# A weight chunk's low part computed by four GpSimd instructions of 256 columns in place of one of 1024

## Chip, cores and metric
The kernel runs on one core of a Trainium2 chip. The metric is the device time of one execution in microseconds, the median over runs. Before the change it is 3107.26 us, median of 3 runs from 3105.87 to 3110.26.

## The reference, cut to what matters
One inference step of a two-layer encoder over 640 tokens (512 of a new stream, 128 of eight running ones), model width 1024, all in float32:

```
x = LN(a*x + 0.5 * FFN1(x))        # SwiGLU, hidden width 2816
x = LN(a*x + Mixer(x))             # layer 0: GLA (4 heads), layer 1: gated DeltaNet, GDN (8 key, 16 value heads)
x = LN(a*x + 0.5 * FFN2(x))
```

Each mixer is a projection of x, a recurrence evaluated in chunks of tokens (in GDN with a triangular solve), a norm, a gate and an output projection. Outputs are the new x and the new states of the mixers.

## The kernel before, in words
Float32 accuracy comes from splitting each operand of a large product into a high part that TensorE takes directly (`fp32r`) and a low part, the remainder. A product is then three matmuls: high by high, high by low, low by high.

**Weights as a stream.** All large weights lie in HBM as 368 chunks of 128 x 1024 in the order of their use. A chunk T passes four queues. SP loads it into `raw[:, T % 2]` (line 313). ACT rounds it into `wh`, the high part (line 292), once TensorE is done with chunk T-2, whose buffer it takes. POOL computes `wl = raw - wh` (line 320, in `pool_supply`) when the high part is there, and its signal `lo_ready` releases two things: TensorE's tile T (in `pe_tile` line 257, in `pe_tile_parts` line 766) and SP's load of chunk T+2 (line 312). There are two buffers each of `raw`, `wh` and `wl`, so a chunk is converted while TensorE works on the chunk before. A full tile is 48 matmuls of 320 columns (8 blocks of rows, 3 products, 2 halves of the tokens); in the second and third down projection of an FFN it is 42.

**Which chunks line 320 serves.** 312 of 368. The other 56, at the end of each phase and the first four of the next, go through `pool_chunk` (line 717) with the same subtraction in one instruction; between them `pool_ln` computes the low part of x in pieces of 320 columns (line 727).

**The rest of the order.** The program is a row of phases, `PLAN`: FFN, GLA, FFN, FFN, GDN, FFN. Each engine has its own program in that order and waits on semaphores. In FFN phases DVE multiplies gate and up parts and splits the product: a cast to `hh` (line 394) and a subtraction `hl = hid - hh` (line 396), both operands of which lie in SBUF. In GLA and GDN the tiles of the projection (line 773) are laid in pieces between the small matmuls of the recurrence (`parts(...)` in GDN), and DVE does the recurrence's elementwise work: in GLA, per head, `tensor_scalar` twice (line 1214), a product (line 1217), two sums (line 1221) and the normed output (line 1230); in GDN, per key head, the convolution (a scaling, line 1818, then three `scalar_tensor_tensor`, line 1821, and small copies, lines 1810, 1827, 1828) and the loop over token tiles, `key_ends` (line 1997, two instructions) then `less_old` (line 2006), which TensorE's line 1572 waits for, then the state update (line 2059).

At the start of the program DVE splits x itself, eight casts (line 2141) and eight subtractions (line 2143), while the first two weight chunks are converted.

Of the kernel before, what the change touches and what calls it, by code (L numbers as in the profile page):

```python
# [20 lines left out]
F32 = mybir.dt.float32  # L21
F32R = mybir.dt.float32r
U32 = mybir.dt.uint32
ALU = mybir.AluOpType
# [3 lines left out]
D = 1024  # L28
# [80 lines left out]
def build(nc, wstream, x_in, consts, ln_cols, w_a1, w_a2, b_a, norm_cols, w_ab, a_dt, conv_w, hist_in,  # L109
          gla_s, gdn_s, y_out, gla_p_out, gdn_p_out, hist_out, gla_s_out, gdn_s_out):  # L110
    with ExitStack() as ctx:
        def sb(name, shape, dt=F32):
            return ctx.enter_context(nc.sbuf_tensor(name, shape, dt))
# [7 lines left out]
        raw = sb("raw", [P, 2, D])  # L121
        wh = sb("wh", [P, 2, D], F32R)
        wl = sb("wl", [P, 2, D], F32R)
# [55 lines left out]
        def tile(b, per, i, j):  # L179
            return b + per * i + j if isinstance(i, int) else Tile(b, per, i, j)  # L180
# [10 lines left out]
        lo_ready = Signal("chunk_lo_ready")  # L191
# [102 lines left out]
        def loop(eng, n, body, peel=0):  # L294

            for i in range(peel):
                body(i)
            with eng.Fori(peel, n) as i:
                body(i)
# [15 lines left out]
        def pool_supply(pool, first, end):  # L315
            def body(i):
                for par in range(2):
                    T = tile(first, 2, i, par)
                    pool.wait_ge(hi_ready.sem, hi_ready.at(T))
                    pool.tensor_tensor(wl[:, par, :], raw[:, par, :], wh[:, par, :].bitcast(F32),  # L320
                                              ALU.subtract)\
                       .then_inc(lo_ready.sem, lo_ready.by)
            loop(pool, (end - first) // 2, body)


# [1948 lines left out]
```

## Time and profile before
| what | value |
|---|---|
| median of 3 runs | 3107.26 us |
| profiled execution, own time | 3106.18 us |
| its span | 3104.3 us |
| granted TensorE clock, mean | 0.987 |
| PE busy | 2989.6 us, 96% of the span |
| DVE busy | 1283.1 us, 41% |
| ACT busy | 981.1 us, 32% |
| POOL busy | 995.3 us, 32% |

The span is the part of the execution between the first and the last instruction that the profiler records. An engine's idle time costs only where the chain of waits runs through it; a busy engine is busy also while an instruction of it is held up. In the timeline views a row is a start, a duration, the engine, the line of the source, the operation, what is written from what, and in brackets the engine's idle time before and what ended it.

### The profile page before, as it was taken

To read this page: it belongs to the slowest core of one execution; us is meant where nothing else is said; L and a number is where in the kernel's file an instruction comes from. 1 tells how busy PE (TensorE), PEld (TensorE's weight loads), DVE (VectorE), ACT (ScalarE), POOL (GpSimd) and SP (SyncE) were. 2 spreads that over 40 slices of the span, in tenths; PEclk is the share of its full clock that TensorE was granted. 3 is DMA by queue.
4 is the path that set the end of the run, shared out by engine and by line. 5 is a ranking of instruction groups with operands and counts; after the bars stand their busy time and mean duration, and the time that the engine had idled before them with its cause. 6 is when DMAs were issued, how large, how long until landed. Compare 5 with 4: busy or idle time off the path is not lost.

```text
span 3104.3 us, 60404 instructions
## 1 busy us (share of the span) xinstructions
PE 2989.6 (96%) x25186; PEld 2848.3 (92%) x25186; DVE 1283.1 (41%) x2012; ACT 981.1 (32%) x1849; POOL 995.3 (32%) x452
## 2 busy tenths in 40 slices
PE   8999999999999999999999989999999979999997
PEld 8999997887999999999999988888988869999997
DVE  3222233334621212532222567777376756212135
ACT  2111126333411111421111365454344444111113
POOL 3333343221433333443333431112221105333332
PEclk9999999999999999999999989999999989999999
DMA  4222221222222222222222212211221112222222
GB/s 136 75 75 75 82 89 55 70 84 70 84 68 75 75 82 75 75 75 75 75 82 75 82 35 71 70 66 56 77 71 65 57 40 87 70 76 75 84 75 84
DMA packets 63469, 230.56 MB, mean 74 GB/s; under 512 B 8385, under 2 KB 12353, under 8 KB 59906
## 3 DMA queue, kind: packets, MB, share of 16 engines
q1 hardware_dynamic: 58050, 200.27, 20.0%
q10 hardware_dynamic: 5184, 26.74, 2.4%
q8 instruction: 199, 3.26, 0.4%
q14 instruction: 36, 0.29, 0.0%
HBM read 209.76 MB, written 17.22 MB: 73 GB/s over the span
## 4 chain that ended last, share of the span: by engine, by line
PE 83%; DVE 9%; issue 4%; ACT 4%; POOL 0%; DVEq 0%; ACTq 0%; POOLq 0%
PE gem L264 56%; PE gem L773 11%; PE gem L471 4%; PE msc L1485 1%; PE msc L1493 1%; DVE work L1821 1%; PE msc L758 1%; DVE work L637 1%; PE msc L1572 1%; DVE msc L654 1%; DVE work L1997 1%; PE msc L1013 1%; PE gem L821 1%; DVE work L2033 1%; PE msc L1021 1%
## 5 line engine op out<-in xcount | busy, mean ns | idle before, releaser
L320 POOL TENSOR_TENSOR wl<-raw,wh 128x1024 fp32r<-128x1024 f32 x312 | 781.5, 2505 | 1868.6 <-ACT wh L292 1851.8
L292 ACT CAST wh<-raw 128x1024 fp32r<-128x1024 f32 x302 | 317.0, 1050 | 1357.5 <-PE gem L264 1337.2
L264 PE MATMUL gem<-xh,wh 128*128 128x320 f32 x2592 | 590.8, 309 | 0.3 <-POOL wl L320 0.3
L264 PE MATMUL gem<-xh,wl 128*128 128x320 f32 x2592 | 590.5, 309 | 0.0
L264 PE MATMUL gem<-xl,wh 128*128 128x320 f32 x2592 | 590.4, 309 | 0.0
L264 PEld LDWEIGHTS gem<-xh,wh 128*128 128x128 f32 x2592 | 433.2, 188 | 0.5 <-issue 0.5
L264 PEld LDWEIGHTS gem<-xl,wh 128*128 128x128 f32 x2592 | 433.5, 188 | 0.0
L264 PEld LDWEIGHTS gem<-xh,wl 128*128 128x128 f32 x2592 | 433.2, 188 | 0.0
L391 DVE TENSOR_TENSOR work<-work,gem 128x640 f32<-128x640 f32 x85 | 69.8, 821 | 848.2 <-PE gem L264 819.2
L773 PE MATMUL gem<-xh,wh 128*128 128x320 f32 x1056 | 272.1, 339 | 9.3 <-DVE xh L2141 9.3
L264 PE MATMUL gem<-hh,wh 128*128 128x320 f32 x1216 | 277.4, 309 | 1.2 <-DVE hl L1252 1.2
L264 PE MATMUL gem<-hl,wh 128*128 128x320 f32 x1216 | 277.0, 309 | 0.0
L264 PE MATMUL gem<-hh,wl 128*128 128x320 f32 x1216 | 277.0, 309 | 0.0
L396 DVE TENSOR_TENSOR hl<-work,hh 128x640 f32 (+1 forms) x88 | 243.1, 2763 | 10.2
L773 PE MATMUL gem<-xl,wh 128*128 128x320 f32 x1056 | 243.0, 311 | 0.2 <-issue 0.2
L773 PE MATMUL gem<-xh,wl 128*128 128x320 f32 x1056 | 242.7, 311 | 0.0
L446 DVE SCALAR_TENSOR_TENSOR x<-x,gem 128x640 f32 x72 | 59.1, 821 | 387.4 <-PE gem L264 387.4
L264 PEld LDWEIGHTS gem<-hh,wh 128*128 128x128 f32 x1216 | 203.1, 188 | 1.7 <-issue 1.7
L264 PEld LDWEIGHTS gem<-hl,wh 128*128 128x128 f32 x1216 | 203.4, 188 | 0.0
L264 PEld LDWEIGHTS gem<-hh,wl 128*128 128x128 f32 x1216 | 203.2, 188 | 0.0
L773 PEld LDWEIGHTS gem<-xh,wh 128*128 128x128 f32 x1056 | 171.6, 191 | 31.5 <-issue 16.6
L773 PEld LDWEIGHTS gem<-xh,wl 128*128 128x128 f32 x1056 | 179.2, 191 | 0.0
(321 smaller groups left out, 4108.5 us busy)
## 6 DMA issues: line engine op xcount, KB each, us to landing
raw<-wstream SPq DMA_DIRECT2D x368, 512.0 KB, 3.4
work<-gdn_s ACTq DMA_DIRECT2D x8, 1024.0 KB, 4.9
gdn_s_out<-work ACTq DMA_DIRECT2D x8, 1024.0 KB, 5.5
work<-gla_s ACTq DMA_DIRECT2D x4, 1024.0 KB, 5.5
gla_s_out<-work ACTq DMA_DIRECT2D x4, 1024.0 KB, 3.9
x<-x_in SPq DMA_DIRECT2D x2, 1280.0 KB, 8.0
y_out<-x SPq DMA_DIRECT2D x16, 160.0 KB, 1.8
gdn_p_out<-work ACTq DMA_DIRECT2D x8, 128.0 KB, 5.8
```

The lines of the kernel that those rows point to most:

```text
L264: mm = pe.matmul(gem[:, par, s, 0:HALF], w, r[:, k, s * HALF:(s + 1) * HALF], start=(k == 0 and n == 0), stop=(k == kts - 1 and n == 2))
L292: act.copy(wh[:, par, :], raw[:, par, :]).then_inc(hi_ready.sem, hi_ready.by)
L320: pool.tensor_tensor(wl[:, par, :], raw[:, par, :], wh[:, par, :].bitcast(F32), ALU.subtract)\
L391: dve.tensor_tensor(halves(hid), halves(gate), tile_slot(T, 1), ALU.mult)\
L396: dve.tensor_tensor(hl[:, i, :], hid, hh[:, i, :].bitcast(F32), ALU.subtract)\
L446: dve.scalar_tensor_tensor(out=halves(xt), in0=halves(xt), scalar=scale, in1=slot(par), op0=ALU.mult, op1=ALU.add).then_inc(evacuated[par] ...
L471: mm = pe.matmul(gem[:, j % 2, j // 2, 0:HALF], w, r[:, k, in_half(s)], start=(k == 0 and n == 0), stop=(k == kts - 1 and n == 2))
L637: dve.scalar_tensor_tensor(out=centre[s][:, a:e, :], in0=mean_bank(s).unsqueeze(1).broadcast_to([P, e - a, HALF]), scalar=-1.0 / D, in1=x[ ...
L654: dve.reciprocal(rstd_bank(s), spread[:, s, :]).then_inc(rstd_ready.sem, rstd_ready.by)
L758: mm = pe.transpose(out[:, col(t)], src[:, col(t)], ident)
L773: mm = pe.matmul(gem[:, par, s, 0:HALF], w, r[:, k, s * HALF:(s + 1) * HALF], start=(k == 0 and n == 0), stop=(k == KT - 1 and n == 2))
L821: pe.matmul(bank(j, s), w[:, k, :], xh[:, k, in_half(s)], start=k == 0 and n == 0, stop=False)
```

## The change
In `pool_supply`, line 320, the one subtraction over 1024 columns becomes four over 256 columns each, issued one behind the other without a wait between them. Only the fourth carries the signal `lo_ready`. The amount of data, the buffers and all waits stay. `pool_chunk` (line 717) and `pool_ln` (line 727) stay as they are.

```diff
                     pool.wait_ge(hi_ready.sem, hi_ready.at(T))
-                    pool.tensor_tensor(wl[:, par, :], raw[:, par, :], wh[:, par, :].bitcast(F32),
-                                              ALU.subtract)\
-                       .then_inc(lo_ready.sem, lo_ready.by)
+                    for n in range(4):
+                        q = slice(n * D // 4, (n + 1) * D // 4)
+                        ins = pool.tensor_tensor(wl[:, par, q], raw[:, par, q], wh[:, par, q].bitcast(F32),
+                                                 ALU.subtract)
+                    ins.then_inc(lo_ready.sem, lo_ready.by)
```

## Rows read from the trace of the kernel before

**Rows 1.** The page: busy time by engine, and the chain's shares.

```profile
PE 2989.6 (96%) x25186; PEld 2848.3 (92%) x25186; DVE 1283.1 (41%) x2012; ACT 981.1 (32%) x1849; POOL 995.3 (32%) x452
...
PE 83%; DVE 9%; issue 4%; ACT 4%; POOL 0%; DVEq 0%; ACTq 0%; POOLq 0%
```

**Rows 2.** Tile wl: durations min/median/max in ns, then who waited (us, times).

```profile
L320 POOL TENSOR_TENSOR wl<-raw,wh x312: 2337/2411/3028, 5.4 to 3035.8; 128x1024 fp32r<-128x1024 f32 x156
...
  PEld gem L773: 8.2, 1
...
  PE gem L264: 0.3, 1
```

**Rows 3.** The page's groups: count, busy us, mean ns, idle before.

```profile
L292 ACT CAST wh<-raw 128x1024 fp32r<-128x1024 f32 x302 | 317.0, 1050 | 1357.5 <-PE gem L264 1337.2
```

**Rows 4.** PE's waits over the whole span: total us, times, longest.

```profile
PE msc L1572 <- DVE work L2006: 9.5, 14, 1.0
...
PE msc L1053 <- DVE work L1230: 7.3, 4, 4.6
```

**Rows 5.** Timeline, first FFN, POOL: a 42-matmul down tile; the last chunks.

```profile
301.01 2.41 POOL L320 TENSOR_TENSOR wl<-raw,wh 128x1024 fp32r<-128x1024 f32 x1 [3.76 <-ACT wh L292]
...
430.37 2.68 POOL L320 TENSOR_TENSOR wl<-raw,wh 128x1024 fp32r<-128x1024 f32 x1 [4.50 <-ACT wh L292]
433.01 2.99 POOL L717 TENSOR_TENSOR xl<-raw,xh 128x1024 fp32r<-128x1024 f32 x1
```

**Rows 6.** Timeline, DVE's line 396: beside POOL's rows 5, and by itself.

```profile
430.92 2.82 DVE L396 TENSOR_TENSOR hl<-work,hh 128x640 f32 x1
...
868.79 0.83 DVE L396 TENSOR_TENSOR hl<-work,hh 128x640 fp32r<-128x640 f32 x1
```

**Rows 7.** Timeline, POOL's 320-column instructions in a row, and DVE beside them.

```profile
479.24 3.05 POOL L727 TENSOR_TENSOR xl<-x,xh 128x320 fp32r<-128x320 f32 x3
...
499.80 2.52 POOL L727 TENSOR_TENSOR xl<-x,xh 128x320 fp32r<-128x320 f32 x3
...
479.41 1.05 DVE L625 TENSOR_TENSOR work<-work,x 128x320 f32<-128x320 f32 x1
```

**Rows 8.** Timeline, one GDN head: DVE, POOL, ACT and PE.

```profile
2058.96 0.47 DVE L1997 TENSOR_SCALAR work<-work,gq 128x128 f32<-128x128 f32 x2
...
2064.80 2.37 POOL L320 TENSOR_TENSOR wl<-raw,wh 128x1024 fp32r<-128x1024 f32 x1 [16.54 <-ACT wh L292]
...
2065.21 2.23 DVE L1997 TENSOR_SCALAR work<-work,gq 128x128 f32<-128x128 f32 x2
2066.19 0.63 ACT L1757 ACTIVATE work<-msc,gq 128x128 f32<-128x128 f32 x2 [0.67 <-PE msc L1554]
2067.37 0.59 DVE L2006 SCALAR_TENSOR_TENSOR work<-msc,gq,work 128x128 f32<-128x128 f32 x2
...
2068.02 0.71 PE L1572 MATMUL msc<-work 128*128 128x128 f32 x4 [0.99 <-DVE work L2006]
...
2070.65 0.61 DVE L2059 SCALAR_TENSOR_TENSOR work<-work,gq,msc 128x128 f32<-128x128 f32 x2 [0.92 <-PE msc L1584]
```

**Rows 9.** Timeline, one GLA head: DVE, POOL and PE.

```profile
590.18 2.81 DVE L1214 TENSOR_SCALAR work<-work,cs 128x256 f32<-128x256 f32 x2 [3.76 <-PE msc L1036]
590.43 2.41 POOL L320 TENSOR_TENSOR wl<-raw,wh 128x1024 fp32r<-128x1024 f32 x1 [7.91 <-ACT wh L292]
...
592.91 2.28 DVE L1217 TENSOR_TENSOR work<-work 128x2048 f32<-128x2048 f32 x1
...
599.78 0.44 PE L1053 MATMUL msc<-cs,work 128*128 128x128 f32 x2 [0.91 <-DVE work L1230]
```

**Rows 10.** Timeline: the start (DVE, PE), and the first convolution of GDN.

```profile
10.11 2.65 DVE L2141 CAST xh<-x 128x640 fp32r<-128x640 f32 x1
...
27.69 0.53 PE L264 MATMUL gem<-xh,wh 128*128 128x320 f32 x2 [0.28 <-POOL wl L320]
...
1802.68 4.82 DVE L1821 SCALAR_TENSOR_TENSOR work<-work,convw 128x664 f32<-128x664 f32 x3
```

## The prediction, on record before the run

> **What bounds the kernel now.** I read the busy times first, then the chain, then who waits for `wl`, then PE's waits, and last the timeline where POOL and DVE work at the same time. TensorE is busy 2989.6 of 3104.3 us and holds 83% of the chain; POOL is busy a third of the time and holds 0% of it [rows 1]. So 114.7 us is all the idle time that TensorE has, and nothing done to POOL can win more. POOL itself is waited for only twice: 8.2 us at the very first tile, where the program starts and everything is still being loaded, and 0.3 us at one tile after it [rows 2]. A longer POOL instruction would therefore cost nearly nothing. But DVE holds 9% of the chain, and DVE is held up by POOL. Line 396 takes 0.83 us by itself and 2.82 us when it comes 0.55 us after a chunk's subtraction has begun: it ends at 433.74, 0.69 us after POOL's end at 433.05 [rows 5, 6]. DVE had to wait until POOL's whole instruction was over. The change cuts that instruction into four, so the question is where such a wait ends in an idle TensorE, and whether DVE gets in between two quarters.
>
> **Does DVE get in between?** Two places of the trace say yes. At 433.01 the next POOL instruction follows the last without a pause, and it takes 2.99 us where 2.41 is usual [rows 2, 5]: the extra 0.58 us is line 396, which waited and went first. And three 320-column instructions in a row take 3.05 us at 479.24 against 2.52 us at 499.80; beside the first three a DVE subtraction of 0.5 us waited, took 1.05 us in all, and was done at 480.46, well before POOL's third [rows 7]. The 0.53 us that POOL lost is that instruction. So I reckon with strict turns: a quarter of POOL, one contending DVE instruction, a quarter, and so on. The Trainium skill speaks against it (GPSIMD Engine Reference, section 2.1, Instruction dispatch): a core of that engine goes on to its share of the next instruction as soon as its share of this one is done, so the four quarters might run as one. In the rows above the instructions followed each other just as closely and DVE still got in, so I keep the rule for a rival.
>
> **The price of a quarter.** Not in the trace. The nearest rows are 2.41 us for 1024 columns and 2.52 / 3 = 0.84 us for 320 in a row [rows 2, 7]. The line through both is (2.41 - 0.84) / 704 = 2.23 ns per column; 256 columns are 0.84 - 64 x 0.00223 = 0.70 us, four are 2.79 us, 0.38 more than now. Lower end: no fixed part at all, 2.41 us, nothing more. Below that nothing is possible to gain, since the same columns are read. Upper end: each quarter as dear as 320 columns, 3.36 us, 0.95 more. I take 0.70, which lies nearest the 320-column row and uses both.
>
> **What it costs where POOL is not contended: nothing.** 312 x 0.38 = 119 us more of POOL's time, hidden behind TensorE's tiles. In the tightest tiles, 42 matmuls, the distance between two chunks is 2.41 + 3.76 = 6.17 us [rows 5]; cast and hand-over take some 1.1 of it (1.05 the cast [rows 3]), POOL 2.41, so a chunk is ready 2.65 us before its tile; 0.38 comes off. Worst is the chunk at 430.37, beside line 396, whose next tiles are the narrow ones: 6.17 - 1.1 - 2.68 = 2.4 us now. There DVE's 0.69 us now falls inside the chunk, after a quarter, and no longer behind it: 2.4 - 0.38 - 0.69 = 1.3 us remain. It would need quarters of over 1.0 us to make TensorE wait. SP's loads, released by the same signal, come up to 1.1 us later and land one or two tiles ahead of need; the six chunks of line 717 that end a phase shift by 0.4 to 1.0 us and have a whole tile to spare. Line 396 gets 1.6 us faster, for nothing: TensorE's waits name it nowhere.
>
> **Where the wait of DVE ends in TensorE: GDN.** Take one head [rows 8]. Line 1997, two instructions, takes 0.47 us alone and 2.23 us beside the chunk at 2064.80; line 2006 follows at 2067.37, and TensorE idles 0.99 us for it. What else line 2006 needs was there at 2066.19, when ACT, which waited for the same products, went on. In turns: quarter to 2065.50, first instruction to 2065.73, quarter to 2066.43, second to 2066.66 in place of 2067.44. That is 0.77 us earlier, and 0.99 - 0.77 = 0.22 us of TensorE's wait is left. Behind it wait two `scalar_tensor_tensor` of the convolution, which now take turns with the last two quarters and end where they ended, near 2069.8; line 2059 after them idles 0.92 us for TensorE today, so the gain passes on. The 14 waits of that place, 9.5 us [rows 4], are seven of about 0.99, each behind such a chunk, and seven of 0.37 without one. 7 x 0.77 = 5.4 us. Bounds: with quarters of 0.84 it is 0.5 each, 3.5; with both instructions let in behind one quarter 0.99 each, 6.9.
>
> **GLA.** Line 1214, two instructions of 0.3 us, waits out the chunk at 590.43 and pushes line 1217 to 592.91. All of it is one thread down to line 1230, for which TensorE idles 0.91 us at 599.78 [rows 9]. In turns: first instruction to 590.46, quarter to 591.16, second to 591.43, quarter to 592.13, then line 1217: 0.78 us earlier, which passes down the thread to TensorE. Of the four waits, 7.3 us [rows 4], three of 0.9 stand behind such a chunk; the fourth of 4.6, in the last head, does not. 3 x 0.8 = 2.4 us; bounds 1.5 (dear quarters) and 3.3 (1.1 each, with a small wait ahead of it).
>
> **The start and other places.** The wait of 0.28 us at 27.69 grows by 0.4, as its chunk is late. The first chunks sit in DVE's row of casts and subtractions of x, without a pause in it: the third cast, 2.65 us now [rows 10], comes earlier, but later ones pay the other quarters, and in the sum four quarters stand in the row in place of one whole, 0.4 us more. Together +0.8. At the first convolution of GDN, 4.82 us for three [rows 10], turns save one quarter or two, but the small copies behind it can pay them back: between -1 and +0.5 us, taken as 0. The like chunk in the other heads ends in waits of DVE for ACT or TensorE.
>
> **The sum.** -5.4 - 2.4 + 0.8 = -7.0 us. The profiled execution took 3106.18 us, 1.9 more than its span, and lies 1.1 below the median of the runs: 3099.2 for a profiled execution, 3100.2 for the median. Its own range, from the bounds (-6.9 - 3.3 + 0.4 - 1 = -10.8 and -3.5 - 1.5 + 1.9 + 0.5 = -2.6, where 1.9 is the start at the dear quarter): 3096 to 3105.
>
> **Rivals.**
> *The relief is used up.* TensorE's next wait grows by what the last one lost: at line 2059 or the next turn of ACT, which idles 0.67 us at 2066.19 and so has little more in hand than the gain. For it: TensorE runs in order, and each head is one long thread between the engines. Against it: the waits behind are of DVE and ACT for TensorE. Half or none of the gain is left: 3103 to 3108, say 3106.
> *Slower: POOL keeps the way through all four quarters.* One mechanism, at lines 1997 and 1214: a wait until POOL's end becomes a wait until the fourth quarter's end, 0.38 us longer, in 7 + 3 heads 3.8 us, at the first convolution 0.4, with the start 0.8: +5.0, so 3112; with quarters of 0.84 the same places pay 0.95 each, 10.5, and the start 1.9: 3120. It decides when the next quarter is in before DVE's waiting instruction. For it: POOL needs no semaphore between quarters, as it did in the rows. Against it: [rows 5, 7]. It is the result that the rule on the cores running ahead would give.
> *More is won.* DVE keeps its turn over two instructions, lines 1997 and 1214 pay a single quarter: -6.9 - 3.3 + 0.4 = -9.8, so 3097; against it, the second instruction of line 1214 let POOL in today [rows 9].
> *The cut does not happen* (the four run as one on POOL's queue): then the count of POOL's instructions stays, and the time; I give this nothing of its own, the diff issues four.
>
> **How the numbers follow.** Forecast 0.55, used up 0.25, slower 0.12, more 0.08. 0.2% of the median, 6.2 us, is what a measurement of this kernel can tell from no change: faster is below 3101.1, slower above 3113.5. Of the forecast's range about three quarters lies below 3101.1: 0.55 x 0.75 + 0.08 = 0.49, a little for the second case: faster 0.50. Of the slower rival half lies above 3113.5, with some of what I haven't seen: 0.09. Same: 0.41. The range takes in the forecast's own, nearly all of the second and third cases and the lower edge of the slower one: 3094 to 3111.
>
> **What would show it.** Line 320 with 1248 instructions of 0.6 to 0.75 us, and longer where DVE has its turn. Line 396 down from 2.82 to some 1.3 us. In GDN, line 1997 beside a chunk at 1.4 to 1.5 us in place of 2.23, and TensorE's wait at line 1572 near 9.5 - 5.4 = 4.1 us; in GLA, line 1053 near 5. POOL waited for by TensorE at no new place. Wrong it would be if line 396 grew past 3 us (POOL keeps the way), if line 1572's wait fell and other waits of TensorE rose by as much (used up), or if tiles of line 264 waited for `wl` (a quarter dearer than 1.0 us).

## Result, and the profile after

The changed kernel takes 3090.53 us (median of 6 runs, 3089.18 to 3097.22) against 3108.45 us (6 runs of the kernel before beside them, 3104.72 to 3114.36). The ratio is 0.9947, interval 0.9937 to 0.9958: 16.5 us faster, between 13.1 and 19.6 (the medians alone lie 17.9 us apart; gains here go by the ratio). Repeated on another chip it was 3088.90 against 3102.93 us, ratio 0.9955 (0.9941 to 0.9969). The forecast of 3100.2 had the direction and the place, and less than half of the gain; 3090.5 lies 3.5 us below the lower end of the range. The profiled execution took 3090.81 us, with a span of 3089.0 us.

In the changed file lines behind 320 stand two later: the split is line 322, and lines 396, 983, 1045, 1053, 1214, 1217, 1397, 1572, 1997 and 2006 are 398, 985, 1047, 1055, 1216, 1219, 1399, 1574, 1999 and 2008.

The page after: busy time by engine, the chain's shares, and the costliest group of POOL.

```profile
PE 2984.2 (97%) x25186; PEld 2843.7 (92%) x25186; DVE 1127.4 (36%) x2012; ACT 981.1 (32%) x1849; POOL 1208.0 (39%) x1388
...
PE 68%; issue 21%; POOL 6%; DVE 3%; ACT 2%; POOLq 0%; ACTq 0%; DVEq 0%
...
L322 POOL TENSOR_TENSOR wl<-raw,wh 128x256 fp32r<-128x256 f32 x1248 | 996.9, 829 | 1642.8 <-ACT wh L292 1631.2
```

POOL has 936 instructions more (1388 against 452) and 213 us more of busy time, DVE 156 us less with the same 2012 instructions [rows 1]: its instructions stand held up for less long. Of the 15.3 us between the two profiled spans, 9.9 are idle time of TensorE (114.7 before, 104.8 after) and 5.4 its busy time, with the same count of matmuls. In the chain DVE falls from 9% to 3%, and POOL, 0% before, has 6%. Neither that share nor the 21% of "issue" (4% before) is time lost, as TensorE is busy for 97% of the span: the chain follows whoever released an instruction last. What TensorE waited for POOL stands in the tile's own view, after:

```profile
L322 POOL TENSOR_TENSOR wl<-raw,wh x1248: 715/740/2785, 5.3 to 3023.5; 128x256 fp32r<-128x256 f32 x179
...
  PEld gem L775: 8.6, 1
  PE gem L264: 0.7, 1
  PE gem L775: 0.5, 1
```

Three single waits. Two are in the first 30 us [rows 2 has both]; the third is a new one, at the end of GDN:

```profile
2546.23 0.53 PE L775 MATMUL gem<-hh,wh 128*128 128x320 f32 x2 [0.51 <-POOL wl L322]
```

The four pieces last 0.4 us longer there than the one, and TensorE's tile is 0.43 us late; 6 us on it has made that good, by a shorter wait at line 264. Next TensorE's waits for DVE at the two places of the forecast, after (us in total, times, longest):

```profile
PE msc L1574 <- DVE work L2008: 2.6, 7, 0.4
...
PE msc L1055 <- DVE work L1232: 4.5, 1, 4.5
```

In GDN seven of the 14 waits are gone altogether, and the seven of 0.37 us that stood beside no chunk remain: 9.5 to 2.6 us, 6.9 less. In GLA the three of 0.9 us are gone and the one in the last head remains: 7.3 to 4.5 [rows 4]. The forecast had 4.1 and about 5.

Timeline after, first FFN, POOL and DVE: a chunk beside line 398, and one by itself.

```profile
401.37 3.69 POOL L322 TENSOR_TENSOR wl<-raw,wh 128x256 fp32r<-128x256 f32 x4 [4.08 <-ACT wh L292]
...
401.91 1.15 DVE L398 TENSOR_TENSOR hl<-work,hh 128x640 f32 x1
...
408.54 2.83 POOL L322 TENSOR_TENSOR wl<-raw,wh 128x256 fp32r<-128x256 f32 x4 [3.48 <-ACT wh L292]
```

Four uncontended quarters take 2.83 us (forecast 2.79). Beside them line 398 takes 1.15 us where it took 2.82 [rows 6], and is over while POOL still works: DVE does get in between two quarters. POOL pays for it with 3.69 us in place of 2.83, and no tile waits.

One GDN head after (POOL, DVE, ACT, PE), instruction by instruction where it counts:

```profile
2055.27 0.73 POOL L322 TENSOR_TENSOR wl<-raw,wh 128x256 fp32r<-128x256 f32 x1 [16.12 <-ACT wh L292]
...
2055.96 1.43 POOL L322 TENSOR_TENSOR wl<-raw,wh 128x256 fp32r<-128x256 f32 x2
...
2055.69 0.40 DVE L1999 TENSOR_SCALAR work<-work,gq 128x128 f32<-128x128 f32 x1
...
2056.01 0.77 DVE L1999 TENSOR_SCALAR work<-work,gq 128x128 f32<-128x128 f32 x1
2056.69 0.60 DVE L2008 SCALAR_TENSOR_TENSOR work<-msc,gq,work 128x128 f32<-128x128 f32 x2
...
2056.66 0.63 ACT L1759 ACTIVATE work<-msc,gq 128x128 f32<-128x128 f32 x2 [0.67 <-PE msc L1556]
...
2057.05 0.46 PE L775 MATMUL gem<-xl,wh 128*128 128x320 f32 x2
2057.34 0.71 PE L1574 MATMUL msc<-work 128*128 128x128 f32 x4
```

The two instructions of line 1999 end at 2056.09 and 2056.78, each 0.09 us behind the end of a quarter (2056.00; and 0.73 behind 2055.96 is 2056.69). Line 2008 starts 1.42 us after the start of the chunk's first quarter; before it was 2067.37 - 2064.80 = 2.57 us after the chunk's start [rows 8]. That is 1.15 us earlier (forecast 0.77). Line 1574 has no wait in brackets any more.

The wait row of before gave 0.99 us for that idle time, yet 1.15 us were won. TensorE's products ahead of it in the kernel before:

```profile
2066.57 0.46 PE L773 MATMUL gem<-xl,wh 128*128 128x320 f32 x2
```

Two such products last 0.46 us together where a single one lasts 0.31, so they start 0.15 us apart and overlap; the next could have started at 2066.57 + 2 x 0.15 = 2066.87, while the row counts idle time from 2067.03. It started at 2068.02: 1.15 us were lost, 0.16 more than the row says.

One GLA head after, POOL and DVE:

```profile
589.44 0.74 POOL L322 TENSOR_TENSOR wl<-raw,wh 128x256 fp32r<-128x256 f32 x1 [7.48 <-ACT wh L292]
...
590.13 0.79 POOL L322 TENSOR_TENSOR wl<-raw,wh 128x256 fp32r<-128x256 f32 x1
...
590.88 2.78 POOL L322 TENSOR_TENSOR wl<-raw,wh 128x256 fp32r<-128x256 f32 x1
...
589.45 0.87 DVE L1216 TENSOR_SCALAR work<-work,cs 128x256 f32<-128x256 f32 x1
...
590.25 2.82 DVE L1219 TENSOR_TENSOR work<-work 128x2048 f32<-128x2048 f32 x1
```

The first instruction of line 1216 is under way before POOL starts; the second waits out one quarter, line 1219 another, and then POOL's third quarter waits out line 1219 (2.78 us; quarters of that length are these three alone, one in each of the first three heads). Line 1219 ends 3.63 us after the chunk's start where line 1217 ended 4.76 after it [rows 9]: 1.13 us earlier (forecast 0.78).

### The profile page after: what moved, and what is told of

The parts are those of the page before. It is cut to its first block, busy times and chain, and to the rows that moved or that the text cites. A ratio compares the mean times of both kernels' runs of the same rounds, so it can differ in the third digit from the quotient of the medians.

```text
span 3089.0 us, 61340 instructions
## 1 busy us (share of the span) xinstructions
PE 2984.2 (97%) x25186; PEld 2843.7 (92%) x25186; DVE 1127.4 (36%) x2012; ACT 981.1 (32%) x1849; POOL 1208.0 (39%) x1388
## 4 chain that ended last, share of the span: by engine, by line
PE 68%; issue 21%; POOL 6%; DVE 3%; ACT 2%; POOLq 0%; ACTq 0%; DVEq 0%
PE gem L264 55%; POOL wl L322 6%; PE gem L775 5%; PE gem L473 4%; DVE work L639 1%; DVE msc L656 1%; PE msc L1015 1%; PE msc L1023 1%; PE msc L823 0%; ACT xh L528 0%; PE gem L823 0%; ACT x L533 0%; DVE work L662 0%; POOL xl L729 0%; DVE x L614 0%
## 5 line engine op out<-in xcount | busy, mean ns | idle before, releaser
L322 POOL TENSOR_TENSOR wl<-raw,wh 128x256 fp32r<-128x256 f32 x1248 | 996.9, 829 | 1642.8 <-ACT wh L292 1631.2
L264 PEld LDWEIGHTS gem<-xl,wh 128*128 128x128 f32 x2592 | 433.3, 188 | 0.0
L775 PEld LDWEIGHTS gem<-xl,wh 128*128 128x128 f32 x1056 | 177.7, 189 | 1.5 <-issue 0.8
```

Of the source, the lines that this page charges most:

```text
L264: mm = pe.matmul(gem[:, par, s, 0:HALF], w, r[:, k, s * HALF:(s + 1) * HALF], start=(k == 0 and n == 0), stop=(k == kts - 1 and n == 2))
L322: ins = pool.tensor_tensor(wl[:, par, q], raw[:, par, q], wh[:, par, q].bitcast(F32), ALU.subtract)
L775: mm = pe.matmul(gem[:, par, s, 0:HALF], w, r[:, k, s * HALF:(s + 1) * HALF], start=(k == 0 and n == 0), stop=(k == KT - 1 and n == 2))
```

## Experiments

All were compared over five rounds with the kernel before on the same chip. "Gain" is (1 - ratio) x 3105, with the interval's ends. The kernels differ in which chunks of `pool_supply` are cut, and into how many pieces; each diff is against the kernel before, and `pieces` replaces the 4 of the loop over n. In e6 to e9 and in e11 the pairs of chunks are written out one by one in place of the loop, and lines stand three later than in the changed kernel (1577, 1058, 988, 1402 for 1574, 1055, 985, 1399).

**By phase.** Three kernels, each with the cut in one mixer or in the FFN phases.

e1_gdn_only:
```diff
-                pool_supply(pool, done, T0 + 2)
+                pool_supply(pool, done, T0 + 2, 4 if ph[0] == "gdn" else 1)
```


> Four instructions for the chunks of the GDN phase alone (54 of 312). Turns (the gain comes where a DVE instruction of the recurrence's thread waits for a chunk): seven waits of TensorE for line 2006 lose 0.99 us each and the total falls by 7 x 1.16 = 8 us. Spread (the gain is a general one of shorter POOL instructions, or the clock's): 54/312 of 16.5 us, 3 us.

3095.26 us (5 runs) against 3105.31 (27), ratio 0.9965 (0.9952 to 0.9979): gain 10.9 us (6.5 to 14.9). Line 1574's wait 2.6 us, line 1055's 7.3.

e2_gla_only:
```diff
-                pool_supply(pool, done, T0 + 2)
+                pool_supply(pool, done, T0 + 2, 4 if ph[0] == "gla" else 1)
```


> Four instructions in the GLA phase alone (22 chunks). Turns: three heads with 1.57 us each, 4.7 us less; TensorE's waits at the line after 1230 fall from 7.3 to 4.5 us. Spread: 22/312 of 16.5 us, 1 us.

3099.89 us (11 runs), ratio 0.9987 (0.9978 to 0.9996): gain 4.0 us (1.2 to 6.8). Line 1055's wait 4.5 us, line 1574's 9.6.

e3_ffn_only:
```diff
-                pool_supply(pool, done, T0 + 2)
+                pool_supply(pool, done, T0 + 2, 4 if ph[0] == "ffn" else 1)
```


> Four instructions in the four FFN phases alone (236 chunks, the start among them). Turns: line 396 falls from 2.8 to 1.15 us in 80 places and nothing comes of it; only the start moves, by -1.3 at the third cast and +0.4 at the tile of 27.69 us: -0.9, within 1 us of before. Spread: 236/312 of 16.5 us, 12 us less.

3104.78 us (11 runs), ratio 1.0000 (0.9991 to 1.0009). Line 398 falls to 1.15 us here too, 142 us of DVE's time, and the time doesn't move. So the gain is in GDN and GLA, and all that DVE saves in the FFN phases buys nothing.

**By place.** The seven GDN chunks of the waits alone, the 47 others of GDN alone, then the contended chunks of GLA with them.

e6_gdn_seven:
```diff
+        SPLIT = (245, 251, 257, 263, 277, 283, 289)
...
+                    pieces = 4 if T in SPLIT else 1
```


> Four instructions for seven chunks only, those beside which line 1997 waits (chunks 245, 251, 257, 263, 277, 283, 289 of the stream); the rest as before, POOL's loop written out. Turns: the whole gain of the GDN phase, 7 x 1.16 = 8 us less. Rival, convolution (the gain of GDN comes from the convolution's instructions, which wait for other chunks): nothing, within 2 us.

3097.30 us (12 runs) against 3105.78 (24), ratio 0.9972 (0.9963 to 0.9981): gain 8.7 us (5.9 to 11.5), by 7 chunks of 312.

e7_gdn_others:
```diff
+        SPLIT = [T for T in range(240, 294) if T not in (245, 251, 257, 263, 277, 283, 289)]
...
+                    pieces = 4 if T in SPLIT else 1
```


> The other 47 chunks of the GDN phase in four, the seven whole. Turns: nothing, within 2 us; TensorE's waits for line 2006 stay at 9.5 us. Rival, convolution: most of the 8 us.

3104.37 us (11 runs), ratio 0.9992 (0.9981 to 1.0003): gain 2.5 us (-0.9 to 5.9), not told from none. Line 1577's wait stays at 9.6 us. This kernel has its loop written out too, so that is not what e6 gained.

e8_eleven:
```diff
+        SPLIT = (1, 78, 84, 90, 245, 251, 257, 263, 277, 283, 289)
...
+                    pieces = 4 if T in SPLIT else 1
```


> Four instructions for eleven chunks of 312: the seven of GDN, the three of GLA beside which line 1214 waits, and the second of the program. Turns: 8.1 + 4.7 + 1.3 = 14 us less, the whole effect of the change, with 0.4 us more where a tile waited for a chunk at 27.69 us. Rival, spread over all chunks: 11/312 of it, nothing.

3096.99 us (7 runs), ratio 0.9968 (0.9956 to 0.9980): gain 9.9 us (6.2 to 13.7), short of the 14 expected (chunk 1 is the program's second). TensorE's waits in its profile, GLA:

```profile
PE msc L1058 <- DVE work L1235: 4.5, 1, 4.5
PE msc L988 <- DVE work L1168: 4.1, 3, 1.4
```

Line 1058 waits as little as with all chunks cut, but line 988 has gone from 1.4 us to 4.1 in three waits: all but 0.3 us of each head's gain was given back at the next chunk (79, 85, 91), which was still whole. Here the relief is used up, as one of the rivals had it. In the changed kernel line 985 has no wait at all, since that chunk is cut too. Hence the next run, with both chunks of each head.

e9_thirteen:
```diff
+        SPLIT = (78, 79, 84, 85, 90, 91, 245, 251, 257, 263, 277, 283, 289)
...
+                    pieces = 4 if T in SPLIT else 1
```


> Four quarters in 13 chunks alone: the six at the seams of the first three GLA heads (78, 79, 84, 85, 90, 91) and the seven of the GDN heads at which line 1997 stood beside a whole chunk; the other 299 chunks of line 320 stay whole. Turns at the contended places (my theory): GLA 3 x 1.6 = 4.7 and GDN 7 x 1.16 = 8.1, so -12.8, between -9 and -17 us, TensorE's wait at line 1055 (here 1058) from 7.3 to 4.5 us, and the wait for line 1165 or its neighbour of the next chunk, which grew to 4.1 us where the second chunk stayed whole, back at about nothing. Rival (many small waits all over the program make up a good part of the 16 us): -5 to -8 us.

3092.78 us (5 runs) against 3102.93 (9), ratio 0.9965 (0.9952 to 0.9979): gain 10.9 us (6.5 to 14.9). Waits in its profile, with none left at line 988:

```profile
PE msc L1490 <- DVE work L1930: 6.0, 4, 4.3
...
PE msc L1058 <- DVE work L1235: 4.5, 1, 4.5
...
PE msc L1577 <- DVE work L2011: 2.6, 7, 0.4
PE msc L1402 <- DVE work L1845: 2.4, 1, 2.4
```

Compared matmul by matmul with the profile of before, each of the three heads of GLA gains 1.6 us (0.25 at line 1045, the rest at lines 1053 and 983), and each of the seven of GDN about 1.15.

e11_all_but_thirteen:
```diff
+        WHOLE = (78, 79, 84, 85, 90, 91, 245, 251, 257, 263, 277, 283, 289)
...
+                    pieces = 4 if T not in WHOLE else 1
```


> The complement of the run with 13 chunks: 299 chunks in four quarters, and those 13 (78, 79, 84, 85, 90, 91 in GLA, 245, 251, 257, 263, 277, 283, 289 in GDN) whole. Turns at the contended places (my theory): no gain that can be told, 0 with an interval of some 3 us to either side; TensorE's waits at lines 1574 and 1055 (here 1577 and 1058) stay at 9.6 and 7.3 us, while line 398 (here 401) falls to 1.15 us. Rival (small gains all over the program make up the 3 to 5 us by which the changed kernel beat the 13 chunks): -3 to -6 us.

3101.85 us (11 runs) against 3105.07 (15), ratio 0.9989 (0.9980 to 0.9998): gain 3.4 us (0.6 to 6.2). That is more than my theory had: the 299 other chunks are worth a little. Waits in its profile:

```profile
PE msc L1577 <- DVE work L2011: 9.6, 14, 1.0
...
PE msc L1058 <- DVE work L1235: 7.3, 4, 4.5
...
PE msc L1490 <- DVE work L1930: 5.7, 4, 3.6
...
PE msc L1402 <- DVE work L1845: 1.1, 1, 1.1
```

The first two are those of before. The last is the first convolution of GDN: 1.9 us before, and 1.9 and 2.4 in e8 and e9, where its chunks are whole; 1.1 here, in e1 and in the second profile of the changed kernel, 1.2 in e7. The first profile of the changed kernel, with 2.0, doesn't fit.

The row of line 1490 (1485 before, 1487 in the changed kernel) belongs to the triangular solve in the last head of GDN, where another chunk stands beside four short DVE instructions. The kernel before, these four by themselves and beside the chunk, and TensorE's wait behind them:

```profile
2499.44 1.31 DVE L1935 TENSOR_TENSOR work<-work,cs 32x160 f32<-32x160 f32 x4
...
2502.23 3.42 DVE L1935 TENSOR_TENSOR work<-work,cs 32x160 f32<-32x160 f32 x4
...
2506.44 0.76 PE L1485 MATMUL msc<-work 32*32 32x32 f32 x40 [4.35 <-DVE work L1925]
```

After:

```profile
2486.35 2.24 DVE L1937 TENSOR_TENSOR work<-work,cs 32x160 f32<-32x160 f32 x4
...
2489.79 0.76 PE L1487 MATMUL msc<-work 32*32 32x32 f32 x40 [3.57 <-DVE work L1927]
```

That is 0.8 us. The wait is 3.6 us in every profile in which this chunk was cut into quarters (both of the changed kernel, e1, e7, e11), 4.3 in e2, e3, e6, e8 and e9, which leave it whole, and 2.8 with eighths (e5, e10).

**By size.** Halves and eighths in place of quarters, everywhere.

e4_halves:
```diff
-                pool_supply(pool, done, T0 + 2)
+                pool_supply(pool, done, T0 + 2, 2)
```


> Two instructions of 512 columns everywhere. Turns: a half lasts about 1.27 us; in GDN the first of the two instructions of line 1997 goes after the first half and the second still waits for the second half's end, so line 2006 is as late as before; in GLA the product of line 1217 waits for the second half in the same way: no gain there, 0 to 1 us at the start. Spread: a part of the 16.5 us, some 8.

3102.74 us (11 runs) against 3105.31, ratio 0.9989 (0.9980 to 0.9998): gain 3.4 us (0.6 to 6.2), where 0 to 1 was expected. Line 1574 still waits 9.2 us and line 1055 8.0, so it isn't won there; where it is, the traces don't show. Timeline of its GDN head:

```profile
2064.98 1.27 POOL L322 TENSOR_TENSOR wl<-raw,wh 128x512 fp32r<-128x512 f32 x1 [16.51 <-ACT wh L292]
...
2065.40 0.94 DVE L1999 TENSOR_SCALAR work<-work,gq 128x128 f32<-128x128 f32 x1
...
2066.21 1.30 POOL L322 TENSOR_TENSOR wl<-raw,wh 128x512 fp32r<-128x512 f32 x1
...
2066.26 1.33 DVE L1999 TENSOR_SCALAR work<-work,gq 128x128 f32<-128x128 f32 x1
```

This is the clearest picture of the turns. The first DVE instruction waits out the first half and ends 0.09 us behind it; by then POOL's second half has begun, and the second DVE instruction waits out that, to 2067.59. That is 2.61 us after the chunk's start, and with one whole chunk it was 2.64 (2067.44 - 2064.80 [rows 8]). Two instructions that share the chunk need a cut of more than two.

e5_eighths:
```diff
-                pool_supply(pool, done, T0 + 2)
+                pool_supply(pool, done, T0 + 2, 8)
```


> Eight instructions of 128 columns everywhere. By the line through 1024 and 320 columns an eighth costs 0.41 us, eight 3.3 us, 0.9 us more than one and 0.45 more than four. Turns: the waits of TensorE behind chunks are gone with four already, so no more is won: 13 to 17 us less, as with four. Were the fixed part dearer, tiles of line 264 would wait for wl and the time would rise.

3088.13 us (5 runs) against 3105.78, ratio 0.9942 (0.9928 to 0.9957): gain 18.0 us (13.4 to 22.4), no more than the quarters by these intervals. TensorE's wait for the low part, which includes the start:

```profile
PE gem L775 <- POOL wl L322: 11.8, 3, 9.8
```

**A version from these results.** Eighths in GLA and GDN, whole chunks in the FFN phases, and the changed kernel once more beside it.

e10_mixers_eight:
```diff
-                pool_supply(pool, done, T0 + 2)
+                pool_supply(pool, done, T0 + 2, 8 if ph[0] in ("gdn", "gla") else 1)
```


> Eight instructions of 128 columns per chunk in GLA and GDN, one of 1024 in the FFN phases. Turns: the same as four everywhere plus at most 0.3 us per head, because a DVE instruction there waits for half the time: -14 to -18 us against before. Rival (the FFN phases carry part of the gain): -8 to -11 us.

after_again is the changed kernel itself, with no edit:

> The changed kernel itself on the same chip as the two others: -16 us as measured before, between -13 and -19. Both theories say the same; it is the yardstick for the two others, and its second profile shows how much TensorE's stretches at half clock differ between two executions of one program.

e10 took 3082.68 us (5 runs, 3080.77 to 3084.47), after_again 3088.90 (5 runs, 3087.40 to 3093.44), the kernel before 3102.93 (9). Ratios 0.9935 (0.9921 to 0.9948) and 0.9955 (0.9941 to 0.9969): e10 gains 20.2 us (16.1 to 24.5), more than the 14 to 18 expected though the interval takes them in, and is the fastest of all; each of its runs is faster than each of the changed kernel's on that chip, though the two intervals overlap. Its waits:

```profile
PE msc L1055 <- DVE work L1232: 4.5, 1, 4.5
...
PE msc L1487 <- DVE work L1927: 4.2, 4, 2.8
...
PE msc L1574 <- DVE work L2008: 2.6, 7, 0.4
...
PE msc L1399 <- DVE work L1842: 0.9, 1, 0.9
```

The first and the third are those of the changed kernel. The last solve (line 1487, longest wait 2.8 us against 3.6) and the first convolution (line 1399, 0.9 against 1.1 in after_again) give 1.0 of the 6 us between the two. TensorE's clock may give about 2.8 more: the mean granted clock over its five runs is 0.9886, over after_again's 0.9868, and runs of the kernel before that were 0.002 apart in it differed by 3.1 us (below). Why the clock should differ, and what the rest is, stays open.

## Why the prediction was wrong

**The mechanism held.** Quarters of 0.69 us from start to start, four 2.83 us; DVE gets in at every seam, the point where one piece ends and the next begins; the waits named shrank; FFN is for nothing (e3). TensorE does wait for POOL at one new place, against the forecast, but the 0.5 us there are made good. The rival in which POOL keeps the way through four quarters is ruled out by line 398 at 1.15 us where it would have needed over 3, and with it the rule of the Trainium skill that spoke for it (GPSIMD Engine Reference, section 2.1, Instruction dispatch: a core starts on the next instruction when its own share of the last is done) doesn't decide here: whatever the cores do between two instructions, the four don't run as one for DVE. "The relief is used up" is right for a partial cut (e8), not for this one.

**The step that failed is the size of the GDN term**, "That is 0.77 us earlier, and 0.99 - 0.77 = 0.22 us of TensorE's wait is left." Measured: 1.15 us, nothing left; 7 x 1.15 = 8.1 us where 5.4 stood, and e6, these seven chunks alone, gains 8.7 (5.9 to 11.5). Two errors point the same way. I set each DVE instruction behind its quarter at 0.23 us, and POOL's next quarter behind that; in the trace the waiting one ends 0.09 us after the quarter, and POOL's next quarter isn't late for it (0.73 us again). And I took 0.99 as all there was to win; the idle row leaves out the 0.16 us by which TensorE's products overlap. So the upper bound of 6.9 for this term was no bound.

**GLA**: 2.4 forecast, 4.8 in the traces (3 x 1.6), 4.0 (1.2 to 6.8) in e2. The thread gained 1.13 in place of 0.78 us by the first of these errors: the product (line 1217, now 1219) gets in 1.48 us after the chunk's start (at 590.13 + 0.79 = 590.92), where the sum had 592.13 - 590.43 = 1.70, and ends 2.15 us behind that seam, where I had 2.28. And the next wait of the same head, at line 983 (1.4 us for three, gone after), was not in my sum, because I read the rows of lines 1053 alone. e8 shows that it belongs to it: with that chunk left whole, the gain is lost there.

**The start**: +0.8 forecast. The wait that I named did grow, from 0.28 to 0.69 us:

```profile
26.84 0.53 PE L264 MATMUL gem<-xh,wh 128*128 128x320 f32 x2 [0.69 <-POOL wl L322]
```

This row starts 0.85 us earlier than its like of before [rows 10], though. Ahead of it TensorE had won some 1.3 us by 20 us. What it was ahead at 12 us, 0.9 us, is the change's: a wait of 1.05 us for the third cast is gone (e8, which of the first chunks cuts the second alone, is 1.3 us ahead there). But two new waits of 0.4 us for later casts and subtractions follow, at 13.8 and 15.0 us, and by 20 us the gain can't be told from TensorE's clock, so I don't count it: with the first chunks whole, TensorE is 1.4 us early by then in e1, e6, e7 and e10, and not at all in e2 and e9. In the trace TensorE's clock rises to the upper of its two levels (2.4 GHz) at 17.3 us in the kernel before, at 12.7 in the changed one, and, both with whole first chunks, at 17.4 in e9 and 11.9 in e10.

**The first convolution**, taken as 0 (-1 to +0.5): its wait fell by about 0.8 us wherever its chunks were cut, but for one profile. **The last solve of GDN**, another 0.8 us, wasn't in the sum at all: of the chunks in the other heads I had said that they end in waits of DVE for ACT or TensorE, and at this one TensorE waits. The two places make up 1.6 of the 3.4 us of e11 and of the 2.5 of e7; the intervals of both take that in.

**What adds up and what doesn't.** 8.1 + 4.8 = 12.9 us are traced to 13 chunks; they gain 10.9 (6.5 to 14.9) alone. The other 299 gain 3.4 (0.6 to 6.2), the sum 14.3 against 14.0 and 16.5 us of the whole. With the two places of 0.8 us 14.5 us are traced (the first convolution's in the second profile alone). Where the last 2 us of the 16.5 come from isn't settled: they are within the interval, and within what differs from one execution to the next. TensorE's clock is one such thing. The changed kernel's two profiles, same program (span, mean granted clock):

```profile
core 0: 3089.0 us, clock 0.988
```

```profile
core 0: 3091.5 us, clock 0.986
```

At half speed for a share s of the span the mean is 1 - s/2, so 0.002 are 0.4% of 3090 us, 12 us at the lower level (1.2 GHz) in the one and not in the other, worth up to 6 us where TensorE is the bound. Measured it is about half: of the runs of the kernel before on the four chips of the experiments, the 15 at 0.986 took 3107.1 us on average and the 21 at 0.988 took 3104.0. The profiled execution of before had 0.987. Of the 5.4 us of busy time by which the first profile of the changed kernel lies below that of before, the overlap above explains 7 x 0.16 = 1.1; the rest can be the clock's, which isn't shown. The waits that the profile puts down to "issue" in the solves differ as well (lines 1485 and 1493: 15.3 us before, 17.5 and 16.3 in the two profiles of the changed kernel). My range had no term for any of that.

## What to carry to other kernels

When a long GpSimd instruction holds up short VectorE instructions on the path of TensorE, cut it into so many pieces that each of the waiting instructions meets a seam within a short piece (here two instructions and four pieces; two pieces gained nothing there), and leave whole what no chain passes through. Price a waiting instruction at the end of the piece plus its own time less 0.13 to 0.2 us, so a short one at next to nothing, and an idle gap of TensorE from the start of the next slot of its overlapping products, not from the row in brackets. When one wait of a thread goes, add the later waits of the same thread, and look whether a second long instruction stands there to take the gain.

## What the runs showed of the hardware

A VectorE instruction held up by GpSimd ended after the piece by its own time less 0.13 to 0.2 us. One of line 1999 (128 x 128) ended 0.08 to 0.09 us after it, for pieces of 256 and of 512 columns, where a single one takes 0.28 us alone (two overlapped take 0.47 [rows 8]); line 396 ended 0.69 us after it and takes 0.83 [rows 5, 6]; line 1219 ended 2.15 us after a quarter and takes 2.28 [rows 9]. So what is saved is small and much the same each time, and only a short instruction is nearly free. GpSimd's subtraction took 0.74 us for 256 columns, 1.27 for 512 and 2.41 for 1024 by itself, and four pieces of 256 back to back took 2.83, so each of the three seams costs about 0.14 us of GpSimd's time. In the other direction that product of 2.28 us held one quarter to 2.78 us: in these rows each engine waits out the whole instruction of the other, and the turn changes at every end.
